# Expert weights of a mixture-of-experts block: one load queue split into two, with longer runs for the second matrix

**Profiler page.** How to read it: one execution, slowest core, us unless ns; L and a number is a source line. 1 busy time by engine, 2 the same in 40 slices (tenths; PEclk the granted TensorE clock), 3 DMA queues, 4 the chain that set the end, 5 groups by cost and what they waited for, 6 DMA issues and landing times.

```text
span 1165.1 us, 12456 instructions
## 1 busy us (share of the span) xinstructions
PE 1116.8 (96%) x4780; PEld 436.4 (37%) x4780; DVE 220.5 (19%) x530; ACT 157.7 (14%) x299; POOL 15.1 (1%) x35
## 2 busy tenths in 40 slices
PE   7999999999999999999999999999989899999998
PEld 5464544533333333333333333333323232333332
DVE  1630011311111111111212111111111111111112
ACT  2114111311010101010111111011010101010000
POOL 0004000000000000000000000000000000000000
PEclk9999999899999999999999999999999999999999
DMA  9823637599999998999999999999999999999996
GB/s 342 306 106 145 242 118 293 222 369 417 417 418 418 418 418 328 417 417 418 419 417 417 418 417 418 418 418 418 418 418 418 418 418 419 418 418 417 418 418 258
DMA packets 86041, 432.32 MB, mean 371 GB/s; under 512 B 7760, under 2 KB 9320, under 8 KB 53256
## 3 DMA queue, kind: packets, MB, share of 16 engines
q1 hardware_dynamic: 84016, 431.27, 91.4%
q10 hardware_dynamic: 2008, 0.82, 0.3%
HBM read 431.01 MB, written 1.05 MB: 371 GB/s over the span
## 4 chain that ended last, share of the span: by engine, by line
PE 63%; DMA 18%; SPq 12%; DVE 4%; issue 2%; ACT 1%; DVEq 0%; ACTq 0%
PE bank L299 22%; DMA ring<-in_expert_w_dram 17%; PE bank L313 14%; SPq L381 7%; PE bank L939 7%; PE bank L321 5%; SPq L384 4%; PE bank L292 3%; PE bank L264 2%; PE bank L1091 2%; PE bank L1071 2%; PE bank L280 1%; PE bank L996 1%; PE bank L929 1%; ACT work L653 1%
## 5 line engine op out<-in xcount | busy, mean ns | idle before, releaser
L299 PE MATMUL bank<-ring,work 128*64 128x512 f32 x2048 | 455.5, 597 | 17.6 <-DMA ring<-in_expert_w_dram 16.8
L299 PEld LDWEIGHTS bank<-ring,work 128*64 128x64 f32 x2048 | 148.5, 137 | 318.4 <-issue 261.9
L313 PE MATMUL bank<-ring,work 128*64 128x512 f32 x1024 | 226.8, 595 | 5.5 <-ACT work L655 2.9
L313 PEld LDWEIGHTS bank<-ring,work 128*64 128x64 f32 x1024 | 73.8, 137 | 137.9 <-issue 137.9
L848 DVE TENSOR_SCALAR work<-bank 128x512 f32<-128x512 f32 x32 | 22.1, 692 | 499.6 <-PE bank L299 482.4
L939 PE MATMUL bank<-ring 128*128 128x512 f32 x224 | 98.5, 594 | 0.0
L647 ACT ACTIVATE work<-work 128x512 f32<-128x512 f32 x32 | 20.1, 629 | 490.3 <-DVE work L848 490.3
L321 PE MATMUL bank<-work,putT 128*128 128x512 f32 (+1 forms) x136 | 62.9, 605 | 0.9 <-DVE work L863 0.9
L292 PE MATMUL bank<-b_rows,bias_pick 128*64 128x512 f32 x256 | 60.6, 592 | 0.0
L264 PE MATMUL bank<-xn,pick 128*64 128x512 f32 x248 | 60.1, 605 | 0.0
L939 PEld LDWEIGHTS bank<-ring 128*128 128x128 f32 x224 | 41.9, 190 | 48.4 <-issue 48.1
(11 more groups left out here) (175 smaller groups left out, 500.1 us busy)
## 6 DMA issues: line engine op xcount, KB each, us to landing
ring<-in_expert_w_dram SPq DMA_DIRECT2D x384, 1024.0 KB, 20.1
ring<-in_w_in_dram SPq DMA_DIRECT2D x8, 2048.0 KB, 19.6
ring<-in_w_out_dram SPq DMA_DIRECT2D x2, 2048.0 KB, 8.0
ring<-in_w_branch_attn_dram SPq DMA_DIRECT2D x1, 2048.0 KB, 9.1
ring<-in_w_branch_pool_dram SPq DMA_DIRECT2D x1, 2048.0 KB, 7.9
ring<-in_w_in_dram SPq DMA_DIRECT2D x1, 1296.0 KB, 7.5
xs<-in_x_dram SPq DMA_DIRECT2D x2, 512.0 KB, 3.9
out_dram<-xs SPq DMA_DIRECT2D x4, 256.0 KB, 2.4
```

Source lines behind the costliest of these rows:

```text
L299: mm = pe.matmul(dst, hTe[:, at:at + SLOTS], w[:, q * BANK:(q + 1) * BANK], start=(k == 0 and not bias_first), stop=(k == KD - 1 and bias_ ...
L313: mm = pe.matmul(ps_out[SLOTS * half:SLOTS * (half + 1), :], actT_e[:, at:at + SLOTS], w[:, col:col + BANK], start=(k == 0), stop=(k == 2 ...
```

**Old kernel.**

| | before |
|---|---|
| time, median of three runs | 1167.75 us |
| profiled execution: its own time, as the span of its trace | 1165.1 us |
| TensorE matmuls busy | 1116.8 us (96%) |
| VectorE / ScalarE / GpSimd busy | 220.5 / 157.7 / 15.1 us |
| read from HBM | 431.01 MB, 371 GB/s over the span |
| loads of expert weights | 384 of 1024 KB each, all begun by SP |
| chain that ended last | PE 63%, DMA 18%, SP's waits 12% |

**Computes.**

```python
x = x + merged.astype(x.dtype) @ w_out[l]
h2 = _rmsnorm(x, ffn_norm_g[l])
...
for e in range(N_EXPERTS):
    gu = tok @ w1[e] + b1[e]
    gate = jnp.minimum(gu[:, :D_EXPERT], SWIGLU_LIMIT)
    lin = jnp.clip(gu[:, D_EXPERT:], -SWIGLU_LIMIT, SWIGLU_LIMIT)
    act = (lin + 1) * gate * jax.nn.sigmoid(SWIGLU_ALPHA * gate)
    out = out + combine[:, e:e + 1] * (act @ w2[e] + b2[e])
```

**Change tried.** The loads of `w2` leave SP's program, and with it SP's two orders of rounds. They are begun by GpSimd in a loop of its own, behind the same conditions on the slots. Each partition now takes two neighbouring rows of `w2`, one run of 8 KB, and `transpose_act` picks the even or the odd columns of the activation so that they meet the right rows. The same change of layout is made in the fallback for experts with over 64 tokens.

```diff
--- before.py
+++ after.py
@@ -251,7 +251,7 @@
         def w2_dram(e, c):
 
             return expert_w2[0][bass.ds(e, 1), c * 2 * P:(c + 1) * 2 * P, :].rearrange(
-                "a (k p) n -> p (a k) n", p=P)
+                "a (p k) n -> p (a k n)", p=P)
 
         PASSES = -(-(T - FIRST_SLOTS) // SLOTS)
         AHEAD = 3
@@ -302,7 +302,8 @@
 
         def transpose_act(pe):
             for j in range(4):
-                mm = pe.transpose(ps_gate[:, j * P:(j + 1) * P], act_e[:, j * P:(j + 1) * P], ident[:, :])
+                rows = act_e[:, j // 2 * 2 * P:(j // 2 + 1) * 2 * P].rearrange("p (n k) -> p k n", k=2)[:, j % 2, :]
+                mm = pe.transpose(ps_gate[:, j * P:(j + 1) * P], rows, ident[:, :])
             return mm
 
         def down(pe, w, c):
@@ -380,9 +381,6 @@
             def load_w1(e, parity, c):
                 sp.dma_start(w1_slot(parity, c), w1_dram(e, c)).then_inc(w1_in[parity][c], 16)
 
-            def load_w2(e, c):
-                sp.dma_start(w2_slot(c).rearrange("p (k n) -> p k n", k=2), w2_dram(e, c)).then_inc(w2_in[c], 16)
-
             for i in range(N_BLOCKS):
                 load_block(i)
 
@@ -399,8 +397,6 @@
             used(B_WP)
             for c in (6, 7):
                 load_w1(0, 0, c)
-            for c in (0, 1):
-                load_w2(0, c)
             load_w1(1, 1, 1)
             sp.wait_ge(s["mergedT_ps"], 2 * TT)
             for c in (2, 3, 4):
@@ -408,8 +404,6 @@
             used(B_WO)
             for c in (0, 1):
                 load_w1(0, 0, c)
-            for c in (2, 3):
-                load_w2(0, c)
 
             def w1_of(e, parity):
                 for c in range(W1_CHUNKS):
@@ -419,31 +413,11 @@
                         sp.wait_ge(gemm1, e - 1)
                     load_w1(e, parity, c)
 
-            def w2_of(e):
-                for c in range(W2_CHUNKS):
-                    if c < W2_CHUNKS - 1:
-                        sp.wait_ge(w2_used, e * (W2_CHUNKS - 1) + (c + 2 - W2_CHUNKS))
-                    else:
-                        sp.wait_ge(gemm2, e)
-                    load_w2(e, c)
-
-
-
             w1_of(2, 0)
-            w2_of(1)
-            with sp.Fori(0, AHEAD) as i:
+            with sp.Fori(0, E // 2 - 2) as i:
                 w1_of(2 * i + 3, 1)
-                w2_of(2 * i + 2)
                 w1_of(2 * i + 4, 0)
-                w2_of(2 * i + 3)
-            with sp.Fori(AHEAD, E // 2 - 2) as i:
-                w2_of(2 * i + 2)
-                w1_of(2 * i + 3, 1)
-                w2_of(2 * i + 3)
-                w1_of(2 * i + 4, 0)
-            w2_of(E - 2)
             w1_of(E - 1, 1)
-            w2_of(E - 1)
 
 
             sp.wait_ge(s["most_ok"], 1)
@@ -455,7 +429,7 @@
                         for c in range(W1_CHUNKS):
                             sp.dma_start(w1_slot(0, c), w1_dram(e, c)).then_inc(f_w, 16)
                         for c in range(W2_CHUNKS):
-                            sp.dma_start(w2_slot(c).rearrange("p (k n) -> p k n", k=2), w2_dram(e, c)).then_inc(f_w, 16)
+                            sp.dma_start(w2_slot(c), w2_dram(e, c)).then_inc(f_w, 16)
             for j in range(2 * TT):
                 tt, cols = j // 2, slice((j % 2) * BANK, (j % 2 + 1) * BANK)
                 sp.wait_ge(s["result_ok"], j + 1)
@@ -498,6 +472,26 @@
                 chain.link(nc.gpsimd.tensor_scalar_mul(diffT[:, j, w:T], dst[:, j, w:T], 1.0 / w))
                 nc.gpsimd.tensor_tensor(diffT[:, j, :], diffT[:, j, :], uT[:, j, :], ALU.subtract).then_inc(s["diff_ok"], 1)
                 src = dst
+
+            def load_w2(e, c):
+                pool.dma_start(w2_slot(c), w2_dram(e, c)).then_inc(w2_in[c], 16)
+
+            def w2_of(e):
+                for c in range(W2_CHUNKS):
+                    if c < W2_CHUNKS - 1:
+                        pool.wait_ge(w2_used, e * (W2_CHUNKS - 1) + (c + 2 - W2_CHUNKS))
+                    else:
+                        pool.wait_ge(gemm2, e)
+                    load_w2(e, c)
+
+            pool.wait_ge(s["branch_ps"], 2 * TT)
+            for c in (0, 1):
+                load_w2(0, c)
+            pool.wait_ge(s["out_ps"], 2 * TT)
+            for c in (2, 3):
+                load_w2(0, c)
+            with pool.Fori(1, E) as e:
+                w2_of(e)
 
 
         @block.scalar
```

**Forecast.** The weight stream, not TensorE, was taken to bound the expert stage. Terms of -12, -6 and +9 us made some 9 us off, or about 1158 us; the forecast was 1157 us, 8 times in 10 between 1143 and 1176.

**Effect.** New time over old: 0.9964, so close to no change.

The kernel takes 1162.24 us (median of 13 runs, 1158.88 to 1166.79) against 1166.84 us before (13 runs). The ratio is 0.9964, with a 95% interval of 0.9949 to 0.9979: some 4.2 us off, 2.5 to 6. The profiled execution of the kernel after took 1165.88 us by its own time (span 1164.1 us), 3.6 us over its median, so its trace shows only 1.0 us of the gain.

The account below looks back on a forecast made before the run.

Parts of the forecast that it names:

- longer runs: Expert stage: w2 in 8 KB packets streams at w1's rate, 9.9 instead of 10.3 us per expert, 12 us off.
- the gap where SP switches its order: From 437 to 466 us the stream falls to 327 GB/s; two independent loops avoid this, 6 us off.
- w2 landing in front of the last w1: At the end, with two queues sharing the engines, 9 us of w2 come before the last w1 bytes, adding 9 us.
- The give-back: At the end, 9 us of w2 come in front of the last w1 bytes, adding 9 us to the sum.
- the first term: Expert stage: 8 KB packets bring w2 to w1's 424 GB/s, 32 times 0.38, 12 us off.
- The stream bounds the expert stage, not TensorE: From 700 to 1100 us DMA engines are always busy (418 GB/s), TensorE 378.06 of 400 us.
- The strongest way to the other side: GpSimd's 8 KB queue feeds no better, w2 sharing adds stalls: about 1175 us; slower by over 0.5% had 0.20.

**Why the gain was less than half of the predicted one.**

The main cause of the measured outcome: the gain of the change is that of the 8 KB runs, and the second queue adds nothing that could be measured, because it gives back in the order of landing what it wins in the stream. The runs alone, with SP's one queue, took 1163.03 us against 1167.95 (ratio 0.9944); the whole change has 0.9964, and the intervals overlap. The stream of the whole change ends 8 us ahead of that of the runs alone (1139.6 against 1148 us), yet both hand TensorE the last w1 chunk of expert 30 at 1110 us. With the second queue up to expert 18, and from 19 on w2 put back behind w1 of the same expert in SP's queue, the stream ended as early and the time was 1156.24 us, 7.5 us under the whole change: that is the price of the order.

The forecast was 1157 us, clearly faster, by a sum of -12 (longer runs), -6 (the gap where SP switches its order) and +9 (w2 landing in front of the last w1). From 1167.75 us that sum gives 1158.75; for the 1 to 2 us between it and the forecast no reason was given. The measured time lies in the stated range (1143 to 1176), but the gain by the ratio is 4.2 us, and stays under the half per cent that was given a chance of 0.61.

The give-back was in the sum, so it is not what failed. The steps that failed are the first term, which is too large, and two costs that the sum left at nothing: the stream should have ended 18 us sooner and ended 12 us sooner, and the work behind the awaited chunk took 1.7 us more.

- *The stream bounds the expert stage, not TensorE.* Right, though late: TensorE's first wait for an expert's weights comes at 744 us in the kernel before and at 812 us in the kernel after. From 260 us on the DMA engines stay busy (share 1.01), and moving only the order of landing moved the time by 7.5 us.
- *Longer runs are worth 12 us.* Right in kind, mis-sized: some 8 us. The sum gave w2 the 424 GB/s of the stretches of w1; with 8 KB runs throughout, the stream came out at 422 instead of 418 GB/s from 260 us on. Over the 851 us to its end, without those of the gap, that is 8 us. A cost was overlooked as well: the transposes of the activation now read every second column. Their line went from 287 to 309 ns each and from 21.0 to 23.8 us in all:

```profile
L305 PE MATMUL bank<-ident,work 128*128 128x128 f32 x128 | 21.0, 287 | 10.1 <-DVE work L856 10.1
```

```profile
L306 PE MATMUL bank<-ident,work 128*128 128x128 f32 x128 | 23.8, 309 | 10.1 <-DVE work L850 10.1
```

  Where TensorE waits for the stream anyway, this is hidden; only the two experts behind the last wait, 0.1 us each, are in the end time.
- *The gap at SP's switch of order is worth 6 us.* Right: 437 to 466 us went from 327 to 421 GB/s.
- *Not in the sum: the start.* In the profiled execution the stream moved less ahead of and in the first expert. From 200 to 240 us it was 240 GB/s instead of the 262 of this line of the kernel before, and from 200 to 260 us 268 instead of 292, which is 1.44 MB or 3.4 us:

```profile
200.00:240.00 40.00, 38.13 (x184) 20.07 (x182) 11.32 (x42) 10.65 (x22) 0.00 (x0) 0.91 0.68 262
```

  TensorE began `up` of the first expert at 224.03 instead of 222.17 us, with a lower granted clock ahead of it (0.61 for 0.99 from 215 to 220 us). Whether that is the reason is not shown. The 8 and 6 us less these 3.4 make 11 of the 12 us.
- *The end gives back 9 us, as w2 lands in front of the last w1.* The size was right (9.3 us: 38.8 less 29.5 us of stream left behind the awaited chunk), the place was not. It was put at expert 31, where TensorE stood only 0.20 us in the kernel before, and whose eight chunks of w1 it took in 13.73 us without a wait in the kernel after. The wait that sets the end is for w1 of expert 30, and w2 of expert 30 was what came in front.
- *Not in the sum: the clock.* The two queues turn many short waits (35 with 16.8 us in all, 0.6 us the longest) into few long ones (5 with 12.3 us, the longest 3.0). Behind the last of them the granted clock fell (0.57 from 1110 to 1113 us), and the eight matmuls behind it took 3.40 instead of 1.94 us, the scatter 3.89 instead of 3.70: 1.65 us in the end time. With 0.2 us of transposes, and less the 0.4 us by which `up` of expert 31 is shorter without its wait (13.84 for 14.26 us), this makes up most of the 54.0 instead of 52.3 us behind the awaited chunk.

In the profiled executions the sum is then -2.7 (the awaited chunk comes sooner: 12 less 9.3) and +1.7 (the work behind it), the 1.0 us by which the spans differ. What the typical execution of the kernel after, 3.6 us shorter than the profiled one, does differently was not traced, so these terms account for the profiled execution and not for all of the 4.2 us.

The strongest way to the other side was that GpSimd's queue feeds the engines no better with 8 KB runs than SP did with 4 KB, and that stalls are added, with 1175 us. The 8 KB runs on GpSimd's queue kept the rate (422 GB/s), so this did not come. With w2 put back to 4 KB runs on GpSimd's queue the stalls came: TensorE waited 32.3 us for w2, and the kernel took 1190.86 us.

**What to carry to other kernels.**

Where the DMA engines never rest, as here, ask what has landed when the awaited chunk lands, and not only when the last byte does: a second queue that keeps the engines busier can deliver early what is needed late, in front of what is needed now. Look for the last load that the compute engine truly waits for and count the bytes that landed ahead of it without need. A gate that holds one stream back may only move the wait to that stream: with GpSimd's w2 held until chunk 5 of the same expert's w1 had landed, the waits for w1 were gone, 9.4 us of waits for w2 stood in their place, and the time was 1161.87 us. One queue in the order of use, in the stage that the transfers bound, brought 7.5 us.

**What the runs showed of the hardware that was not expected.**

- Two queues with work shared the DMA engines by packets, not by bytes: 293 and 288 packets in ten microseconds with 8 KB in both, 367 and 393 with 8 KB in one and 4 KB in the other, which left the latter 37% of the bytes. The Trainium skill, "DMA: Bandwidth & Descriptors", section "SWDGE vs HWDGE vs iDMA", says that the DMA engine takes turns between its internal queues; the counts here agree. This is read from windows of two traces; no run changed the packets of w1.
- The granted clock fell, to the lower of its two levels (0.50 from 933 to 935 us), right behind three of TensorE's four waits of 2.2 to 3.0 us in the kernel after, and behind none of those of up to 0.6 us in the kernel before. Stretches behind the wait of 2.81 us (to 812 us), behind that of 2.80 us (to 1051 us; no fall), and in and behind that of 2.24 us (to 1110 us), with PEclk third from the end:

```profile
813.00:817.00 4.00, 4.00 (x9) 1.32 (x6) 2.14 (x4) 0.63 (x1) 0.00 (x0) 0.57 1.01 422
...
1051.00:1056.00 5.00, 5.00 (x16) 1.86 (x13) 2.88 (x5) 0.63 (x1) 0.00 (x0) 1.00 1.01 421
1107.00:1110.00 3.00, 0.83 (x4) 0.00 (x0) 0.00 (x0) 0.00 (x0) 0.00 (x0) 1.00 1.01 421
1110.00:1113.00 3.00, 2.92 (x8) 0.68 (x8) 0.00 (x0) 0.00 (x0) 0.00 (x0) 0.57 1.00 418
```

- Over its 13 runs the kernel after had a mean granted clock between 0.987 and 0.993. The five runs at 0.989 or below took 1164.34 to 1166.79 us, the eight above 1158.88 to 1162.33. The profiled execution is one of the five.
- From 200 to 240 us, ahead of and in the first expert, the granted clock was 0.91 in both kernels that load w2 in 4 KB runs and 0.83 to 0.87 in all four that load it in 8 KB runs, one profiled execution each. Whether the layout has a part in it was not tried.
